# The first FFN matrix of a decoder layer in seven block products instead of eight

## The chip, the core and the metric

The kernel runs on one core of one Trainium2 chip. The metric is the device time of one run in microseconds (us); less is better. Each core has TensorE (matrix products into PSUM), VectorE, ScalarE, GpSimd and SyncE, which here issues the DMAs. PSUM has eight banks of 128 x 512 float32.

## The reference

One decoder layer on 512 tokens with 1024 features: a mixer with two groups of heads, and behind it a SwiGLU feed-forward part with 2816 (22 x 128) hidden features. The change concerns the last block below, its first matrix `w_ffn_in` above all.

```
for layer in range(DEPTH):                       # DEPTH = 1
    mod = silu(c) @ w_ada + b_ada                # shift, scale, gate for mixer and FFN
    h = rmsnorm(x, norm_pre_mix) * (1 + sc_m) + sh_m
    proj = h @ w_in                              # HGRN2 heads, attention heads, indexer
    ...
    x = x + gt_m * rmsnorm(y, norm_post_mix)

    h = rmsnorm(x, norm_pre_ffn) * (1 + sc_f) + sh_f      # (512, 1024)
    gate, up = split(h @ w_ffn_in, 2)                     # (1024, 2 x 2816)
    y = (silu(gate) * up) @ w_ffn_out                     # (2816, 1024)
    x = x + gt_f * rmsnorm(y, norm_post_ffn)
```

## The kernel before

Each engine has its own instruction list, written out by hand; semaphores order them. Every large product is made from float32 data in three matmuls: a tensor is split into a high part (rounded to the matmul's reduced float32, type fp32r) and a low part (what is left), and high-high, high-low and low-high are added in PSUM. The low-low term is left out. ScalarE makes the high part of a weight tile (`split_hi`, L470), VectorE the low part (`split_lo`, L884), each from a raw tile of 128 x 1024 that SyncE has loaded into one of four slots (`w_raw`, `w_hi`, `w_lo`).

For the first FFN matrix the features lie transposed: `h_hi` and `h_lo` hold eight tiles (K) of 128 features x 512 tokens. A hidden tile of 128 features needs two weight tiles of 1024 x 128, one of gate and one of up. `fin_pass` does four such weight tiles, so two hidden tiles, in a pass: `feature_group` runs over the eight K tiles, and `feature_step` (L1472) issues three matmuls for each, 128 x 128 weights against 512 tokens, into one bank. There are 11 passes of 96 matmuls; the first is interleaved with the making of `h_hi` and `h_lo` and has lines of its own (L1971 to L1978). ScalarE takes Silu of the gate bank (L854), VectorE multiplies it with the up bank (`swiglu`, L1397) into `act`. In each of the first eight passes VectorE also adds one block of the modulation weights to a running sum (`add_tail`, L981 and L984), from a tile that SyncE loads between the weights (`load_tail`). Ahead of the last pass TensorE issues four matmuls that spread a row of gates over the partitions (`gate_rows`, L1693 and L1694), into banks 4 and 5.

The second FFN matrix follows (`row_tile`, L1493, then `last_rows`, L1511): now `act` is split into high and low parts by VectorE (`split_act`, L1424 and L1426), which lie in the places of `h_hi` and `h_lo`; the four first of these wait until the last pass has read the features there (`h_free`). GpSimd makes constants at the start and clears a few tiles; it has no work in the FFN.

Of the kernel before, what the change touches and what calls it, by code (L numbers as in the profile page):

```python
# [7 lines left out]
P = 128  # L31
D_MODEL = 1024
SEQ = 512
# [18 lines left out]
G_HG, G_ATT, G_OUT, G_FIN, G_FOUT = 8, 24, 36, 44, 88  # L52
# [11 lines left out]
SUM_AT = (0, 2, 1, 3)  # L64
LEVELS = 10
# [16 lines left out]
def build(nc, x, c, positions, w_ada, b_ada, norm_post_mix, norm_post_ffn, w_in, w_out, w_ffn_in, w_ffn_out, small_rows,  # L82
# [5 lines left out]
    with ctx:  # L88
# [7 lines left out]
        h_hi, h_lo = sb("h_hi", KT * SEQ, f32r), sb("h_lo", KT * SEQ, f32r)  # L96
# [5 lines left out]
        res = sb("res", 5376)  # L102
        score = sb("score", 1152)
# [5 lines left out]
        first_hi, first_lo = sb("first_hi", 1024, f32r), sb("first_lo", 1024, f32r)  # L109
        second_hi, second_lo = sb("second_hi", 1024, f32r), sb("second_lo", SEQ, f32r)  # L110
# [19 lines left out]
        def part(t, at, n=SEQ):  # L130
# [11 lines left out]
        h32 = [part(act, n) for n in (4096, 4608, 9728, 10752)]  # L142
# [27 lines left out]
        tail_slot = part(adaw, D_MODEL, D_MODEL)  # L170
        silu_g = [part(adaw, 0), part(adaw, SEQ)]

        start_slot = [part(adaw, 0, 2048), part(act, 4096, 2048), part(act, 6144, 2048), part(act, 8192, 2048),
                      part(act, 0, 2048), part(act, 2048, 2048), part(adaw, 0, 2048), part(act, 4096, 2048)]

# [13 lines left out]
        mix_zero, ffn_zero, mix_bias, ffn_bias = (sem(n) for n in ("mix_zero", "ffn_zero", "mix_bias", "ffn_bias"))  # L189
# [17 lines left out]
        ikc_mm, iksq_ok, ikv_mm, ikln, ikr_ok = (sem(n) for n in (  # L207
            "ikc_mm", "iksq_ok", "ikv_mm", "ikln", "ikr_ok"))
        ikn_step, ikn_ok, wt_mm, wt_ok = (sem(n) for n in ("ikn_step", "ikn_ok", "wt_mm", "wt_ok"))
# [15 lines left out]
        mix_hi_ok, mix_lo_ok = sem("mix_hi_ok"), sem("mix_lo_ok")  # L225
        xs_hi, xs_ok = sem("xs_hi"), sem("xs_ok")
        ysq_ok, yln_ok, yrs_ok, yt_ok, res_ok = (sem(n) for n in ("ysq_ok", "yln_ok", "yrs_ok", "yt_ok", "res_ok"))
        h_free = sem("h_free")
# [8 lines left out]
        def _(sp):  # L237
# [89 lines left out]
            def load_tail(k):  # L327
                wait_apart(sum_used, k + SUMS)
                sp.dma_start(tail_slot, w_ada[0][ds(k * P, P), 5 * D_MODEL:6 * D_MODEL]).then_inc(tail_loaded, 16)
# [14 lines left out]
            sp.wait_ge(mix_zero, 1)  # L344
            sp.dma_start(sum_gate_mix[0:1, :], b_ada[0:1, 2 * D_MODEL:3 * D_MODEL]).then_inc(mix_bias, 16)
# [35 lines left out]
            sp.wait_ge(ffn_zero, 1)  # L381
            sp.dma_start(sum_gate_ffn[0:1, :], b_ada[0:1, 5 * D_MODEL:6 * D_MODEL]).then_inc(ffn_bias, 16)
# [6 lines left out]
            with sp.Fori(0, KT) as i:  # L389
                load_fin(i)  # L390
                load_tail(i)
            with sp.Fori(KT, FT // 2) as i:
                load_fin(i)
# [1660 lines left out]
```

## Time and profile before

| | |
|---|---|
| median of 3 runs | 707.67 us (707.61 to 708.34) |
| span of the profiled execution | 706.5 us (nothing is recorded of what lies around it) |
| TensorE busy | 695.3 us, 98%, 3992 matmuls |
| weight loads (PEld) busy | 548.9 us, 78% |
| VectorE busy | 438.8 us, 62% |
| ScalarE busy | 296.4 us, 42% |
| GpSimd busy | 10.3 us, 1%, 37 instructions |
| read from HBM | 86.33 MB, 125 GB/s over the span |

Busy times are sums of instruction spans. A matmul's span holds its pipeline's latency, and spans of neighbours overlap; how fast TensorE goes is read from the distance between two starts. In the profile's lines an operand's type says f32 for both kinds of matmul, the plain one and the one on fp32r tiles; which it is follows from the tiles (`h_hi`, `w_lo` and the like are fp32r, `act` and `res` plain).

### The profile page before, as it was taken

The page shows a single profiled execution, that of the slowest core. Times are in us where ns is not written, and L with a number is a line of the kernel's source. Part 1 is how long each engine was busy: PE and PEld are TensorE (multiplying, and loading weights), DVE is VectorE, ACT ScalarE, POOL GpSimd, SP SyncE. Part 2 cuts the span into 40 slices and gives each one's busy share as a digit, 9 for nine tenths or more (in the row PEclk, how much of TensorE's full clock was granted, in tenths as well). Part 3 has the DMA queues.
Part 4 walks back from the last instruction along what each step waited for, and adds up shares of the span by engine and source line. Part 5 has one row for each costly group of instructions (what it writes and reads, how often), then busy time and mean ns, then how long its engine had stood idle before and what let it go on. Part 6 is the DMA issues. An engine that isn't in the chain of part 4 may idle for free.

```text
span 706.5 us, 11098 instructions
## 1 busy us (share of the span) xinstructions
PE 695.3 (98%) x3992; PEld 548.9 (78%) x3992; DVE 438.8 (62%) x822; ACT 296.4 (42%) x474; POOL 10.3 (1%) x37
## 2 busy tenths in 40 slices
PE   8999999999999999999999999999999999999996
PEld 6576577777777788787888888888888888888885
DVE  4778998889898998888743234333333255334444
ACT  7367544554535335638743423334323131122123
POOL 4000000000000000000000000000000000000000
PEclk9999999999999999999999999999999999999999
DMA  9962222222225658287133555324633314332102
GB/s 286 357 200 70 60 69 83 60 89 60 61 61 171 187 166 310 97 299 199 52 114 79 143 148 148 93 81 123 178 99 97 101 59 149 97 112 89 59 16 105
DMA packets 97702, 88.85 MB, mean 126 GB/s; under 512 B 2735, under 2 KB 86787, under 8 KB 97670
## 3 DMA queue, kind: packets, MB, share of 16 engines
q1 hardware_dynamic: 97670, 88.44, 41.6%
q8 instruction: 18, 0.29, 0.2%
q14 instruction: 14, 0.11, 0.1%
HBM read 86.33 MB, written 2.10 MB: 125 GB/s over the span
## 4 chain that ended last, share of the span: by engine, by line
PE 65%; DVE 2%; issue 0%; DVEq 0%; ACT 0%
PE ps L1472 37%; PE ps L1493 17%; PE ps L1511 6%; PE ps L1832 1%; PE ps L1812 1%; PE ps L1971 1%; PE ps L1978 1%; PE ps L1532 1%; PE ps L1973 1%; PE ps L1825 0%; DVE w_lo L884 0%; DVE act L1259 0%; DVE act L975 0%; DVE res L1264 0%; DVE act L1262 0%
## 5 line engine op out<-in xcount | busy, mean ns | idle before, releaser
L1472 PE MATMUL ps<-h_hi,w_hi 128*128 128x512 f32 x560 | 226.2, 404 | 0.0
L1472 PE MATMUL ps<-h_hi,w_lo 128*128 128x512 f32 x560 | 218.6, 390 | 0.0
L1472 PE MATMUL ps<-h_lo,w_hi 128*128 128x512 f32 x560 | 218.3, 390 | 0.0
L884 DVE TENSOR_TENSOR w_lo<-w_raw,w_hi 128x1024 fp32r<-128x1024 f32 (+1 forms) x108 | 128.0, 1187 | 94.0 <-ACT w_hi L470 93.5
L470 ACT ACTIVATE w_hi<-w_raw 128x1024 fp32r<-128x1024 f32 (+1 forms) x108 | 110.4, 1029 | 108.9 <-PE ps L1493 85.2
L1472 PEld LDWEIGHTS ps<-h_hi,w_hi 128*128 128x128 f32 x560 | 105.2, 188 | 26.4 <-issue 4.7
L1472 PEld LDWEIGHTS ps<-h_hi,w_lo 128*128 128x128 f32 x560 | 105.1, 188 | 22.6
L1472 PEld LDWEIGHTS ps<-h_lo,w_hi 128*128 128x128 f32 x560 | 105.3, 188 | 20.6 <-issue 0.7
L854 ACT ACTIVATE adaw<-ps 128x512 f32<-128x512 f32 x22 | 13.2, 598 | 135.2 <-PE ps L1472 134.2
L1493 PE MATMUL ps<-w_hi,h_hi 128*128 128x512 f32 x176 | 69.6, 396 | 0.0
L1493 PE MATMUL ps<-w_hi,h_lo 128*128 128x512 f32 x176 | 68.5, 389 | 0.0
L1493 PE MATMUL ps<-w_lo,h_hi 128*128 128x512 f32 x176 | 68.5, 389 | 0.0
L1397 DVE TENSOR_TENSOR act<-adaw,ps 128x512 f32 (+1 forms) x22 | 15.1, 688 | 56.9 <-PE ps L1472 56.9
L1424 DVE CAST h_hi<-act 128x512 fp32r (+1 forms) x22 | 9.4, 426 | 56.8 <-PE ps L1493 53.7
L1493 PEld LDWEIGHTS ps<-w_hi,h_hi 128*128 128x128 f32 x176 | 33.0, 188 | 7.2 <-issue 0.2
L1493 PEld LDWEIGHTS ps<-w_lo,h_hi 128*128 128x128 f32 x176 | 33.1, 188 | 7.1 <-issue 0.2
L1493 PEld LDWEIGHTS ps<-w_hi,h_lo 128*128 128x128 f32 x176 | 33.0, 188 | 6.8
L1179 DVE MAX8 top<-score 128x8 f32<-128x256 f32 (+2 forms) x48 | 25.4, 551 | 5.4 <-PE ps L1756 5.4
L1184 DVE MATCH_REPLACE8 score<-top,score 128x256 f32<-128x256 f32 (+2 forms) x48 | 25.9, 543 | 0.0
L1511 PE MATMUL ps<-w_hi,h_hi 128*128 128x512 f32 x64 | 24.9, 389 | 0.0
L1511 PE MATMUL ps<-w_lo,h_hi 128*128 128x512 f32 x64 | 24.9, 389 | 0.0
L1511 PE MATMUL ps<-w_hi,h_lo 128*128 128x512 f32 x64 | 24.9, 389 | 0.0
(282 smaller groups left out, 786.9 us busy)
## 6 DMA issues: line engine op xcount, KB each, us to landing
w_raw<-in_w_ffn_in SPq DMA_DIRECT2D x44, 512.0 KB, 5.7
w_raw<-in_w_in SPq DMA_DIRECT2D x28, 512.0 KB, 4.0
w_raw<-in_w_ffn_out SPq DMA_DIRECT2D x22, 512.0 KB, 3.5
adaw<-in_w_ada SPq DMA_DIRECT2D x12, 512.0 KB, 4.1
act<-in_w_ada SPq DMA_DIRECT2D x12, 512.0 KB, 8.7
adaw<-in_w_ada SPq DMA_DIRECT2D x6, 1024.0 KB, 5.3
act<-in_w_ada SPq DMA_DIRECT2D x6, 1024.0 KB, 5.3
res<-in_x SPq DMA_DIRECT2D x8, 512.0 KB, 5.3
```

The costliest lines, as they stand in the source:

```text
L470: sc.activation(w_hi[slot][:, 0:n], w_raw[slot][:, 0:n], ACT.Copy).then_inc(hi_ok, 1)
L854: sc.activation(silu_g[u // 2], ps[u][:, :], ACT.Silu).then_inc(silu_done[u // 2], 1)
L884: V.tensor_tensor(w_lo[slot][:, 0:n], w_raw[slot][:, 0:n], w_hi[slot][:, 0:n].bitcast(f32), ALU.subtract).then_inc(lo_ok, 1)
L1179: V.max(top8[:, 8 * (t - 1):8 * t], sc_t[t]).then_inc(top_max, 1)
L1184: V.match_replace(out=sc_t[t], in_to_replace=top8[:, 8 * (t - 1):8 * t], in_values=sc_t[t], imm_value=TAKEN).then_inc(top_rep, 1)
L1397: V.tensor_tensor(act[:, ds(i * 2 * SEQ + v * SEQ, SEQ)], silu_g[v], ps[2 * v + 1][:, :], ALU.mult).then_inc(act_ok[v], 1)
L1424: V.tensor_copy(h_hi[:, at], act[:, ds(k * SEQ, SEQ)]).then_inc(xs_hi, 1)
L1472: last = mm(ps[bank][0:rows, :], a, b, start=(k == 0 and n == 0), stop=(k == KT - 1 and n == 2))
L1493: last = mm(ps[2 * t + b][:, :], a, w, start=(first and n == 0), stop=(last_one and n == 2))
L1511: last = mm(ps[2 * t + b][:, :], a, w, start=False, stop=(n == 3 and m == 2))
L1532: return nc.tensor.transpose(ps[k][:, t * P:(t + 1) * P], xn[:, t * D_MODEL + k * P:t * D_MODEL + (k + 1) * P], ident[:, :])
L1812: mm(ps[bank][:, 0:P * (t + 1)], aq[:, t * P:(t + 1) * P], ak[:, 0:P * (t + 1)], start=True, stop=True).then_inc(lg_mm, 1)
```

## The change

For the hidden tiles 2 to 21 the product is done in a seven-product block form. The 2 x 2 blocks are: of the weights, gate and up by the two halves of K; of the features, the two halves of K by the two halves of the tokens (256 each). A tile's four result blocks (gate and up, each for two token halves) come out of seven products of 128 hidden features x 512 (half of K) x 256 tokens, where the plain form has eight. Each product is 4 K tiles x 3 matmuls of 256 columns.

The block form needs sums. GpSimd makes four sums of feature blocks, once (`feature_sum`, 128 x 1024 each), and four sums of weight blocks for each tile (`weight_sums`, 128 x 512 each). These are split into high and low parts like the weights themselves, so a tile now has 3.5 tiles of 1024 columns to split where it had two. The products go into four banks; one bank is read three times while it grows (`snap`, by ScalarE), and VectorE adds the copies to other banks (`gate_half` and the sums into `up`), takes the Silu tile and multiplies. Two hidden tiles alternate between banks 4 to 7 and 0 to 3. To have room, the eight float32 feature tiles are kept apart (`h32`), the split feature sums and later the split `act` lie where `score`, `bias`, `rope` and `adaw` were (`ht_hl`), and some semaphores are merged. The gate rows move into the last tile, ahead of its seventh product. The first pass stays as it was.

The core of the diff:

```diff
-            def load_fin(i):
-                for u, (tile, half) in enumerate(((0, 0), (0, 1), (1, 0), (1, 1))):
-                    wait_apart(lo_ok, i * 4 + (G_FIN - 3 + u))
-                    load_cols(w_ffn_in, i * 256 + (half * D_FF + tile * P), P, u)
+            def load_win(i):
+                for v in range(2):
+                    for half in range(2):
+                        wait_apart(lo_ok, i * 8 + (G_WIN - 13 + 4 * v + half))
+                        load_fin(i, v, half)
...
+            def weight_sums(i, v, last_two):                      # GpSimd
...
+                    pool.wait_ge(lo_ok, i * 8 + (G_WIN - 10 + 4 * v + last_two))
+                if not last_two:
+                    pool.wait_ge(w_loaded[2 * v + 1], i * 16 + (U_FIN[2 * v + 1] * 16 + 16))
+                    pool.tensor_tensor(s1, up_w[:, 0:QUART], up_w[:, QUART:2 * QUART], ALU.add).then_inc(s_ok, 1)
+                    pool.wait_ge(w_loaded[2 * v], i * 16 + (U_FIN[2 * v] * 16 + 16))
+                    pool.wait_ge(s_ok, i * 8 + (4 * v - 7))
+                    pool.tensor_tensor(s2, s1, gate_w[:, 0:QUART], ALU.subtract).then_inc(s_ok, 1)
+                else:
+                    pool.tensor_tensor(s3, gate_w[:, 0:QUART], up_w[:, 0:QUART], ALU.subtract).then_inc(s_ok, 1)
+                    pool.wait_ge(s_ok, i * 8 + (4 * v - 6))
+                    pool.tensor_tensor(s4, gate_w[:, QUART:2 * QUART], s2, ALU.subtract).then_inc(s_ok, 1)
...
+            def win_tile(i, v, next_hi):                          # ScalarE
...
+                snap(p1, 0)
+                next_hi(0)
...
+                snap(u2, 0)
...
+                snap(p5, 2)
+                next_hi(1)
...
+                snap(u3, 0)
+                next_hi(2)
...
+                sc.activation(tile, tile, ACT.Silu).then_inc(silu_done[v], 1)
+                next_hi(3)
...
+            def win_tile(i, v, next_lo, last=False):              # VectorE
...
+                gate_half(0, 1, p1)
+                next_lo(0)
...
+                next_lo(1)
...
+                V.tensor_tensor(up[:, HALF:SEQ], u3, p5, ALU.add).then_inc(up_sum, 1)
...
+                gate_half(1, 2, u2)
...
+                next_lo(2)
...
+                V.tensor_tensor(up[:, 0:HALF], ps[bank + 3][:, 0:HALF], u3, ALU.add).then_inc(up_sum, 1)
+                next_lo(3)
...
+                V.tensor_tensor(tile, tile, up[:, :], ALU.mult).then_inc(act_ok[v], 1)
...
+            def product(bank, slot, half, features, start=False):  # TensorE
+                moving, at, step = features
+                for k in range(4):
+                    wh, wl = (w[slot][:, (4 * half + k) * P:(4 * half + k + 1) * P] for w in (w_hi, w_lo))
+                    hh, hl = (moving[:, n, at + k * step:at + k * step + HALF] for n in range(2))
+                    for n, (a, b) in enumerate(((wh, hh), (wh, hl), (wl, hh))):
+                        last_mm = mm(ps[bank][:, 0:HALF], a, b, start=(start and k == 0 and n == 0),
+                                     stop=(k == 3 and n == 2), skip_group_check=not start)
...
+            def win_tile(i, v, first=False, last=False):
+                x, w, z, y = (4 - 4 * v + b for b in range(4))
+                te.wait_ge(lo_ok, i * 8 + (G_WIN - 7 + 4 * v))
+                te.wait_ge(act_ok[v], i)
+                product(x, 0, 0, b11, True).then_inc(snap_mm, 1)
+                product(w, 0, 1, b21, True).then_inc(group_done, 1)
...
+                te.wait_ge(snap_ok, i * 8 + (4 * v - 7))
+                product(x, 1, 0, t2).then_inc(snap_mm, 1)
+                product(z, 1, 1, t1, True).then_inc(group_done, 1)
...
+                te.wait_ge(snap_ok, i * 8 + (4 * v - 6))
+                product(x, 2, 0, t3).then_inc(snap_mm, 1)
+                te.wait_ge(snap_ok, i * 8 + (4 * v - 5))
+                product(z, 2, 1, b22).then_inc(group_done, 1)
...
+                product(y, 3, 0, t4, True).then_inc(group_done, 1)
```

## Rows read from the trace of the kernel before

**Rows 1.** The page's chain that ended last, by line.
```profile
PE ps L1472 37%; PE ps L1493 17%; PE ps L1511 6%; PE ps L1832 1%; PE ps L1812 1%; PE ps L1971 1%; PE ps L1978 1%; PE ps L1532 1%; PE ps L1973 1%; PE ps L1825 0%; DVE w_lo L884 0%; DVE act L1259 0%; DVE act L975 0%; DVE res L1264 0%; DVE act L1262 0%
```

**Rows 2.** Busy time by stretch: passes 1 to 10; then clock, DMA share, GB/s.
```profile
361.90:579.90 218.00, 218.00 (x964) 180.50 (x963) 76.09 (x84) 72.13 (x77) 0.00 (x0) 1.00 0.41 116
```

**Rows 3.** Timeline of TensorE (start, length): pass 1, pass 2, second matrix.
```profile
362.29 0.39 PE L1472 MATMUL ps<-h_hi,w_hi 128*128 128x512 f32 x1
...
384.05 0.39 PE L1472 MATMUL ps<-h_hi,w_hi 128*128 128x512 f32 x1
...
580.79 0.39 PE L1493 MATMUL ps<-w_hi,h_hi 128*128 128x512 f32 x1
```

**Rows 4.** TensorE's groups by shape: count, busy us, mean ns, idle before.
```profile
L1472 PE MATMUL ps<-h_hi,w_hi 128*128 128x512 f32 x560 | 226.2, 404 | 0.0
L1472 PE MATMUL ps<-h_hi,w_lo 128*128 128x512 f32 x560 | 218.6, 390 | 0.0
...
L1832 PE MATMUL ps<-res 128*128 128x128 f32 x80 | 9.6, 275 | 0.0
...
L1768 PE MATMUL ps<-act 128*128 128x256 f32 x16 | 4.2, 385 | 0.0
```

**Rows 5.** Timeline of TensorE: two merged runs of plain matmuls.
```profile
117.43 1.02 PE L1768 MATMUL ps<-act 128*128 128x256 f32 x4
...
234.26 2.39 PE L1832 MATMUL ps<-res 128*128 128x128 f32 x20
```

**Rows 6.** Weight loads by shape, L1472.
```profile
L1472 PEld LDWEIGHTS ps<-h_lo,w_hi 128*128 128x128 f32 x560 | 105.3, 188 | 20.6 <-issue 0.7
```

**Rows 7.** ScalarE's groups by shape.
```profile
L470 ACT ACTIVATE w_hi<-w_raw 128x1024 fp32r<-128x1024 f32 x100 | 104.9, 1056 | 101.0 <-PE ps L1493 85.2 <-DMA w_raw<-in_w_ffn_in 14.1 <-PE ps L1472 1.5
...
L738 ACT ACTIVATE h_hi<-mix 128x512 fp32r<-128x512 f32 x8 | 4.7, 621 | 3.1 <-DVE mix L1328 3.1
...
L709 ACT ACTIVATE res<-ps 128x256 f32<-128x256 f32 x8 | 3.1, 386 | 1.5 <-PE ps L1730 1.5
```

**Rows 8.** VectorE's groups by shape.
```profile
L884 DVE TENSOR_TENSOR w_lo<-w_raw,w_hi 128x1024 fp32r<-128x1024 f32 x100 | 121.9, 1221 | 93.0 <-ACT w_hi L470 92.7
L1426 DVE TENSOR_TENSOR h_lo<-act,h_hi 128x512 fp32r<-128x512 f32 x22 | 15.2, 692 | 0.8
...
L1217 DVE TENSOR_TENSOR act<-act 128x256 f32<-128x256 f32 x32 | 13.4, 419 | 0.0
...
L1397 DVE TENSOR_TENSOR act<-adaw,ps 128x512 f32 x16 | 11.0, 688 | 41.8 <-PE ps L1472 41.8
...
L984 DVE SCALAR_TENSOR_TENSOR res<-adaw,silu_k,res 128x1024 f32<-128x1024 f32 x8 | 10.3, 1285 | 1.0
```

**Rows 9.** GpSimd's groups by shape.
```profile
L453 POOL COPY block_masks<-block_masks 32x192 f32<-32x192 f32 x3 | 1.0, 339 | 0.2
...
L431 POOL TENSOR_SCALAR dup<-dup 64x128 f32<-64x128 f32 x1 | 0.5, 526 | 0.1
L428 POOL COPY dup<-ident 64x64 f32<-64x64 f32 x2 | 0.5, 229 | 0.1
```

**Rows 10.** The page's DMA issues: count, size, median us to landing.
```profile
w_raw<-in_w_ffn_in SPq DMA_DIRECT2D x44, 512.0 KB, 5.7
```

**Rows 11.** Timeline of VectorE: the last scaled feature tile.
```profile
344.74 0.81 DVE L992 TENSOR_SCALAR act<-ps,scale_ffn,mod 128x512 f32<-128x512 f32 x1
```

**Rows 12.** Timeline of GpSimd and VectorE together, 6.6 to 8.9 us.
```profile
6.61 0.80 DVE L936 TENSOR_SCALAR act<-res,rstd 128x1024 f32<-128x1024 f32 x1 [6.61 <-ACT rstd L501]
6.64 0.22 POOL L445 TENSOR_SCALAR_AFFINE_SELECT block_masks<-block_masks 32x32 f32<-32x32 f32 x1
6.91 0.54 POOL L442 MEMSET block_masks<- 32x16 f32 x1
...
8.06 0.10 POOL L442 MEMSET block_masks<- 32x16 f32 x1
8.12 0.75 DVE L936 TENSOR_SCALAR act<-res,rstd 128x1024 f32<-128x1024 f32 x1 [0.72 <-ACT rstd L501]
8.23 0.71 POOL L443 TENSOR_SCALAR_AFFINE_SELECT block_masks<-block_masks 32x32 f32<-32x32 f32 x1
```

More of the change, by code:

```diff
@@ L141, in build @@
         junk_x = part(res, 4096, 1024)
-        h32 = [part(act, n) for n in (4096, 4608, 9728, 10752)]
+        h32_all = part(act, 7168, KT * SEQ)
+        h32 = [part(h32_all, k * SEQ) for k in range(KT)]
+        ht_32 = [part(act, n, 4 * HALF) for n in (4096, 5120, 6144, 3072)]
         junk, junk_rows = part(act, 5120, 1024), part(act, 8704, 1024)
@@ L464, in _ @@
+            feature_sum(0)
+            feature_sum(1)
+            weight_sums(1, 0, False)
+            feature_sum(2)
+            weight_sums(1, 0, True)
+            feature_sum(3)
+            weight_sums(1, 1, False)
+            weight_sums(1, 1, True)
+            with pool.Fori(2, PAIRS) as i:
+                for v in range(2):
+                    weight_sums(i, v, False)
+                    weight_sums(i, v, True)
         @block.scalar
@@ L856, in _, with first_silu, feature_sum_hi @@
-            with sc.Fori(0, KT + 1) as i:
-                fin_pass(i)
+            def first_silu(v):
+                sc.wait_ge(group_done, G_FIN + 2 * v + 1)
+                sc.activation(act[:, v * SEQ:(v + 1) * SEQ], ps[2 * v][:, :], ACT.Silu).then_inc(silu_done[v], 1)
+            def feature_sum_hi(n):
+                sc.wait_ge(ht_32_ok, n + 1)
+                if n == 3:
+                    sc.wait_ge(group_done, G_WIN)
+                    out, src = (t.rearrange("p (k s) -> p k s", k=4) for t in (h_hi[:, 0:4 * SEQ], ht_32[3]))
+                    out = out[:, :, HALF:SEQ]
+                else:
+                    out, src = part(ht_hi, ht_place[n], 4 * HALF), ht_32[n]
+                sc.activation(out, src, ACT.Copy).then_inc(ht_hi_ok, 1)
@@ L866, in _ @@
+            for k in range(FT // 4 * 4, FT):
+                split_hi(k % 4, U_FOUT[k % 4] + k // 4, G_FOUT - 3 + k)
             for t in range(TT):
@@ L1483, in feature_group, with row_tile @@
                         te.wait_ge(hlo_ok, h_count + k + 1)
-                    feature_step(k, slot, bank, rows, freeing and k < 4)
-            def row_tile(slot, x_slot, t, first=False, last_one=False):
+                    feature_step(k, slot, bank, rows)
+            def row_tile(slot, x_slot, t, first=False, x=(h_hi, h_lo)):
                 at = x_slot * SEQ + t * P
-                xh, xl = h_hi[:, at:at + P], h_lo[:, at:at + P]
+                xh, xl = (half[:, at:at + P] for half in x)
                 for b in range(2):
@@ L1995, in _ @@
+            first_pass()
+            win_tile(1, 0, first=True)
+            win_tile(1, 1)
+            with te.Fori(2, PAIRS - 1) as i:
+                win_tile(i, 0)
+                win_tile(i, 1)
+            win_tile(PAIRS - 1, 0)
+            win_tile(PAIRS - 1, 1, last=True)
+            x_act = (ht_hi, ht_lo)
             te.wait_ge(lo_ok, G_FOUT + 1)
             te.wait_ge(xs_ok, KT + 1)
-            te.wait_ge(act_ok[0], FT // 2)
-            for t in (0, 2, 3, 1):
+            for t in (3, 2, 0, 1):
```

463 lines of the change are left out of this document (296 added, 167 removed).

## The prediction

> **What bounds the kernel now.** I read the page's chain of waits first, then the busy time by stretch, then the timeline of TensorE, then the groups by shape. The chain names TensorE on helper lines: L1472, which issues every matmul of the input projections and of the first FFN matrix, is the largest entry at 37% [rows 1]. The stretch of the first FFN matrix behind its first pass, 361.9 to 579.9 us, shows TensorE busy for 218.00 of 218.00 us at clock 1.00, which is the 2.4 GHz level; VectorE is busy 76 us, ScalarE 72 us, GpSimd not at all [rows 2]. So this stage ends when TensorE has issued its matmuls, and any other engine has to be late by a lot before it costs anything.
>
> What TensorE issues there is even. Pass 1 starts at 362.29 us and pass 2 at 384.05 us: 21.76 us for 96 matmuls, 0.2267 us each [rows 3]. Ten passes (960 matmuls) are 217.6 us, and with four gate matmuls (0.91 us) they reach the first matmul of the second matrix at 580.79 us [rows 3]. The spans of 390 to 404 ns in the groups are latency and overlap; the start-to-start distance is what counts [rows 4].
>
> **What the change removes and adds on TensorE.** Tiles 2 to 21 of the 22 feature tiles (20 of them) each took 48 matmuls of 512 columns, gate and up together. Now each takes seven products x 4 blocks of K x 3 (high-high, high-low, low-high) = 84 matmuls of 256 columns, 1680 in all. The columns fall by an eighth (960 x 512 to 1680 x 256), but the number of matmuls and of weight loads rises by three quarters. So the price of one 256-column matmul decides, and the trace has none of this split fp32 kind: break-even is 217.6 / 1680 = 0.1295 us.
>
> Its bounds from rows: (a) If everything in 0.2267 us scales with the columns, it is 0.1133. (b) At 2.4 GHz 512 columns are 0.2133 us, so 0.0134 us of the 0.2267 are something else; if that is per matmul, it is 0.1067 + 0.0134 = 0.120. Plain fp32 matmuls of 256 columns start 0.212 us apart (four take 1.02 us, the last span is 0.385; a third of the rest), which is two sweeps of 256 columns (0.2133) with nothing on top [rows 4, 5]. The extra 0.0134 is therefore not the price of streaming a column in general, which speaks for (b); nothing excludes (a). (c) The weight load is the danger. One shows 188 ns [rows 6], and if it were exposed for each matmul, the stage would take 1680 x 0.188 = 316 us. Against that stand the 20 attention matmuls with 128 columns: 2.39 us less the last span of 0.275 is 0.111 us from one to the next, each with its own 128-column load [rows 4, 5]. Loads of this size thus flow at 0.111 us, beside a stream that is itself two sweeps of 128 columns, 0.107 us. That is close to what a 256-column matmul asks for, and it gives a floor of 0.111. I take 0.120: 1680 x 0.120 = 201.6 us, a saving of 16.0 us. At 0.1133 the saving is 27.3 us, at 0.111 it is 31.1 us.
>
> **The other engines, per tile of 84 x 0.120 = 10.1 us.** ScalarE: three high parts of 1024 columns and one of 512, four copies of 256 columns out of PSUM, one Silu: 3 x 1.056 + 0.62 + 4 x 0.386 + 0.62 = 5.95 us [rows 7]. VectorE: three low parts of 1024 and one of 512, four sums of 256, one product of 512: 3 x 1.221 + 0.69 + 4 x 0.42 + 0.69 = 6.7 us; the modulation sum adds 1.285 us to every second tile of the first 16 [rows 8]. Both fit under 10.1 us. They also stay out of TensorE's way: a product that adds to a bank waits for the copy of that bank, and each time the product in between (12 x 0.120 = 1.44 us) covers the copy's 0.386 us. Queued behind those copies on ScalarE are the high parts, whose low parts TensorE needs most of a tile later. The two sets of four banks alternate, so the drain of one tile lies beside the next.
>
> GpSimd: four sums of 128x512 per tile. No row has one. From the copies (0.229 us for 64 columns, 0.339 for 192) it would be 0.61 us; from the one arithmetic instruction, 0.526 us for 128 columns, less about 0.2 us of start, 1.5 us [rows 9]. I take 1.5, the nearer kind: 6.0 us per tile, also under 10.1. The four feature sums are twice as long, about 2.8 us each. The last scaled feature tile is written at 345.6 us in this trace [rows 11] and the first seven-product tile starts at 362.3; two feature sums before and eight instructions behind that point come to about 17 us, and the last of them (the operand of the seventh product) is wanted only six products later, 8.6 us into the tile. So the start is covered, if tightly; if the cover were gone, TensorE would wait a few us, once.
>
> Weights: the bytes are the same. The four first-FFN loads of a pass still take 5.7 us each to land [rows 10], but a raw tile now has to serve GpSimd too: load, two sums, high and low part, two more sums, high and low part, roughly 5.7 + 3.0 + 2.3 + 3.0 + 2.3 = 16.3 us per slot, against two tiles of TensorE, 20.2 us. Covered, with 4 us to spare. The renamed semaphores, the eight separate feature buffers (which drop two waits) and the moved gate rows cost nothing that I can see: the gate rows are the same four matmuls, and TensorE has other work on both sides. At the end, the last tile's VectorE queue (gate scaling 2 x 0.69, two act splits of about 1.1 each) reaches bank 3 some 5.0 us after the sixth product, when TensorE, with gate rows, seventh product and two row tiles, is 5.1 us on. I cost that at zero.
>
> **Sum.** The profiled span is 706.5 us; the median of the runs shown, 707.67, is 1.2 us above it. 706.5 - 16.0 = 690.5 for the span, 691.7 us as a run.
>
> **Rivals.** First, GpSimd and VectorE hinder each other. In this trace GpSimd instructions that overlap a VectorE TENSOR_SCALAR stretch until it ends: a MEMSET takes 0.54 us where the next takes 0.10, and an AFFINE_SELECT 0.71 us, ending at 8.94 where the VectorE instruction ends at 8.87; one that began 0.03 us behind VectorE's start kept its 0.22 us [rows 12]. If the same holds between a GpSimd sum and a VectorE instruction with two SBUF inputs, both share one budget: low parts, the SBUF sum, the product, 3 x 1.221 + 0.69 + 0.42 + 0.69 = 5.46 us, plus 0.64 for the modulation sum, plus four GpSimd sums. At 1.5 us a sum this is 12.1 us for 16 tiles and 11.5 for four: 239 us where 217.6 were, so 729 us. It decides against the change from (10.88 - 5.97) / 4 = 1.23 us a sum; at 0.61 us it costs nothing (8.4 us). The rows show it only for other VectorE instructions, and the budget counts whole spans, though neighbours on VectorE overlap a little; so I hold this rival for weaker than the forecast. The Trainium skill has it as a rule (SBUF: State Buffer, section on who interferes with whom): a VectorE instruction with two SBUF inputs contends with a GpSimd instruction that reads SBUF, and whichever starts second is blocked; the overlaps in the trace fit that rule but do not show this pair. Its GPSIMD Engine Reference (section 3.1) gives 4497 ns for a sum of 2048 columns, an estimated 1.12 us for 512; by that the shared budget would be 10.5 us a tile and the time about 700 us.
>
> Second, the surcharge scales: 0.1133 us, saving 27.3, 680.4 us. For it: half the work, half the time; against it the two-sweep rows.
>
> Third, part of the saving is lost to waits (GpSimd sums late, loads late, copies late): a tile between 10.1 and 10.9 us, 692 to 706 us.
>
> Fourth, weight loads are exposed: at 0.188 us a matmul, 98 us slower; the 128-column rows speak against it.
>
> **Chances.** TensorE-bound at about 0.120: 0.44. TensorE-bound at 0.111 to 0.114: 0.17. Some of the saving lost to waits: 0.15. All of it lost, within 0.2% (1.4 us, about what a measurement here can tell from no change): 0.04. Slower, nearly all of it by GpSimd and VectorE in each other's way or late sums: 0.20. Faster is thus 0.76. The likeliest case gives 691.7 us, by itself 688 to 695. The range 680 to 712 takes in the scaling surcharge below and the start of the slower case above; beyond it I leave about 0.03 below and 0.13 above.
>
> **What would show it.** Right: 256-column matmuls 0.120 us apart, tiles 10.1 us apart, TensorE without gaps from 362 to about 565 us. A distance of 0.113 shows the first bound instead. The lock would show as low parts of 1024 columns well over 1.22 us, or GpSimd sums over their usual span, with TensorE idle behind a low part or a copy. Late weights would show as GpSimd or ScalarE idle behind the load. The prediction is wrong if the distance is not 0.120, or if tiles are longer than 84 of them.

## The result, and the profile after

The changed kernel takes 699.46 us (698.24 to 701.65, four runs) against 708.0 us of the kernel before on the same chip: a ratio of 0.9877, 95% interval 0.9859 to 0.9894. It is 1.2% faster, by a little over half of the 16.0 us forecast. 691.7 us was forecast, by itself 688 to 695, with a range of 680 to 712.

The profiled execution was the slowest of the four (span 699.9 us, mean clock 0.994; the others 696.5 to 698.0 us at 0.995 to 0.999). Its chain of waits has TensorE in front as before [rows 1]; what has come up in it is VectorE with two kinds of low parts, of weights (L1017) and of features (L1131):

```profile
PE ps L2175 28%; PE ps L1672 17%; PE ps L1653 6%; PE ps L1690 6%; PE ps L2011 1%; PE ps L1991 1%; DVE w_lo L1017 1%; DVE h_hl L1131 1%; PE ps L2004 0%; DVE act L1125 0%; PE ps L1711 0%; DVE w_lo L1545 0%; ACT h_hl L586 0%; DVE act L1390 0%; DVE act L1108 0%
```

The busy time by stretch of the kernel after: first pass, seven-product tiles, second matrix. The columns are the stretch and its length, then busy us (count) of TensorE, its weight loads, VectorE, ScalarE and GpSimd, then the granted clock, DMA share and GB/s.

```profile
340.47:371.47 31.00, 26.43 (x96) 19.57 (x97) 30.97 (x22) 16.03 (x21) 21.94 (x10) 0.89 0.22 68
371.47:574.84 203.37, 202.76 (x1686) 202.38 (x1684) 198.04 (x202) 115.60 (x182) 128.86 (x75) 1.00 0.43 125
574.84:699.93 125.09, 119.87 (x530) 98.95 (x528) 57.45 (x80) 30.04 (x48) 0.00 (x0) 0.99 0.26 86
```

The same three stretches of the kernel before:

```profile
339.94:362.29 22.35, 22.35 (x97) 17.94 (x98) 13.38 (x18) 17.16 (x21) 0.00 (x0) 1.00 0.24 71
362.29:580.79 218.50, 218.50 (x965) 180.93 (x964) 76.09 (x84) 71.76 (x76) 0.00 (x0) 1.00 0.41 115
580.79:706.45 125.66, 119.84 (x529) 98.91 (x527) 56.60 (x76) 28.78 (x47) 0.00 (x0) 0.99 0.27 88
```

The stretch that the change rewrote went from 218.50 to 203.37 us, 15.1 of the 16.0 us expected; TensorE is still the engine without gaps there [rows 2], but for one of 0.6 us that gate_later below explains. The first pass, whose instructions on TensorE did not change, went from 22.35 to 31.00 us. That is 8.65 us, and with 0.5 us later at its start and 0.6 us less behind the tiles it accounts for the span: 706.5 + 0.5 + 8.65 - 15.1 - 0.6 = 699.9.

The timeline of TensorE after shows the price of a matmul, here in the first tile (a line x2 holds two matmuls):

```profile
372.91 0.40 PE L2175 MATMUL ps<-h_hl,w_hi 128*128 128x256 f32 x2
373.15 0.28 PE L2175 MATMUL ps<-h_hl,w_lo 128*128 128x256 f32 x1
373.27 0.40 PE L2175 MATMUL ps<-h_hl,w_hi 128*128 128x256 f32 x2
```

Three matmuls from 372.91 to 373.27 us are 0.120 us each. Eighteen of the 20 tiles take 10.08 us.

The same timeline at the end of the first pass has the four waits of TensorE, in brackets, and behind the last one matmuls 0.43 us apart (358.73 to 359.16) that were 0.227 us apart before [rows 3]:

```profile
345.96 0.50 PE L2156 MATMUL ps<-h_hl,first_hi 128*128 128x512 f32 x1 [0.21 <-DVE h_hl L1131]
...
351.00 0.50 PE L2156 MATMUL ps<-h_hl,first_hi 128*128 128x512 f32 x1 [1.42 <-DVE h_hl L1131]
...
354.41 0.50 PE L2156 MATMUL ps<-h_hl,first_hi 128*128 128x512 f32 x1 [0.37 <-DVE h_hl L1131]
...
357.71 1.22 PE L1653 MATMUL ps<-h_hl,w_hi 128*128 128x512 f32 x2 [2.57 <-DVE w_lo L1017]
358.73 0.63 PE L1653 MATMUL ps<-h_hl,w_lo 128*128 128x512 f32 x1
359.16 1.05 PE L1653 MATMUL ps<-h_hl,w_hi 128*128 128x512 f32 x2
```

TensorE waits for VectorE's low parts of the features (L1131) and of the first pass's weights (L1017). VectorE, timeline after:

```profile
347.48 6.87 DVE L1131 TENSOR_TENSOR h_hl<-act,h_hl 128x512 fp32r<-128x512 f32 x4
354.28 5.60 DVE L1017 TENSOR_TENSOR w_lo<-w_raw,w_hi 128x1024 fp32r<-128x1024 f32 x2
```

and before, the same four low parts:

```profile
345.46 2.49 DVE L998 TENSOR_TENSOR h_lo<-act,h_hi 128x512 fp32r<-128x512 f32 x4
```

GpSimd beside it, timeline after (L496 are the feature sums, L508 and L511 the first two weight sums):

```profile
347.64 2.76 POOL L496 TENSOR_TENSOR act<-act 128x1024 f32<-128x1024 f32 x1 [2.29 <-DVE act L1125]
350.75 1.35 POOL L508 TENSOR_TENSOR mix<-w_raw 128x512 f32<-128x512 f32 x1 [0.35 <-DMA w_raw<-in_w_ffn_in]
352.25 1.56 POOL L511 TENSOR_TENSOR mix<-mix,w_raw 128x512 f32<-128x512 f32 x1
353.77 2.81 POOL L496 TENSOR_TENSOR act<-act 128x1024 f32<-128x1024 f32 x1
```

Four low parts that took 2.49 us take 6.87 us while GpSimd makes three sums; two of 1024 columns take 5.60 us instead of 2.4 [rows 8].

**The first theory**, then: a GpSimd sum and a VectorE instruction with two SBUF inputs take turns, one whole instruction at a time (the first rival of the prediction), but it costs TensorE in the first pass, where VectorE is on TensorE's path, and not in the tiles. Of the 8.65 us, 2.9 are the fallen clock (TensorE's level of 1.2 GHz; the granted clock is 0.50 from 357.7 to 361.0 us): the last 48 matmuls of the pass take 371.47 - 357.71 = 13.8 us instead of 48 x 0.227 = 10.9. The other 5.8 lie at the waits: 5.2 above the usual 0.23 us between starts, the rest in the matmuls right behind them. **Its rival:** ScalarE and VectorE have longer lists there, and the order of the lists, not GpSimd, makes the low parts late. A second question is how much room the tiles have.

In a tile the turns can be read instruction by instruction, timeline after of both engines:

```profile
432.41 1.34 POOL L508 TENSOR_TENSOR mix<-w_raw 128x512 f32<-128x512 f32 x1 [3.84 <-DVE w_lo L1545]
432.51 0.41 DVE L1570 TENSOR_TENSOR act<-ps,mix 128x256 f32 x1
432.85 1.98 DVE L1545 TENSOR_TENSOR w_lo<-mix,w_hi 128x1024 fp32r<-128x1024 f32 x1
...
433.83 2.16 POOL L511 TENSOR_TENSOR mix<-mix,w_raw 128x512 f32<-128x512 f32 x1
434.75 0.41 DVE L1590 TENSOR_TENSOR ada_rows<-ps,mix 128x256 f32<-128x256 f32 x1
435.09 1.45 DVE L1545 TENSOR_TENSOR w_lo<-w_raw,w_hi 128x512 fp32r<-128x512 f32 x1
```

The sum of 432.41 ends at 433.75; the low part that began at 432.85 ends 1.08 us behind that, at 434.83; the next sum, begun at 433.83, ends 1.16 us behind *that*. A span of 1.98 or 2.16 us thus holds a wait of 0.9 or 1.0. The two VectorE instructions with one input in PSUM (L1570, L1590) keep their 0.41 us. Without the wait a sum of 512 columns is about 1.2 us on GpSimd.

### The profile page after: what moved, and what is told of

Read it like the earlier page. It is cut to its first block, busy times and chain, and to the rows that moved or that the text cites. A ratio compares the mean times of both kernels' runs of the same rounds, so it can differ in the third digit from the quotient of the medians.

```text
span 699.9 us, 13262 instructions
## 1 busy us (share of the span) xinstructions
PE 684.1 (98%) x4712; PEld 572.6 (82%) x4712; DVE 579.1 (83%) x946; ACT 340.5 (49%) x581; POOL 161.1 (23%) x121
## 4 chain that ended last, share of the span: by engine, by line
PE 61%; DVE 4%; issue 1%; ACT 1%; DVEq 0%; ACTq 0%
PE ps L2175 28%; PE ps L1672 17%; PE ps L1653 6%; PE ps L1690 6%; PE ps L2011 1%; PE ps L1991 1%; DVE w_lo L1017 1%; DVE h_hl L1131 1%; PE ps L2004 0%; DVE act L1125 0%; PE ps L1711 0%; DVE w_lo L1545 0%; ACT h_hl L586 0%; DVE act L1390 0%; DVE act L1108 0%
## 5 line engine op out<-in xcount | busy, mean ns | idle before, releaser
L1653 PE MATMUL ps<-h_hl,w_hi 128*128 128x512 f32 x480 | 158.9, 412 | 2.6 <-DVE w_lo L1017 2.6
L2175 PE MATMUL ps<-h_hl,w_hi 128*128 128x256 f32 x640 | 116.1, 283 | 0.0
L1653 PEld LDWEIGHTS ps<-h_hl,w_hi 128*128 128x128 f32 x480 | 86.9, 191 | 25.5 <-issue 5.5
L2175 PEld LDWEIGHTS ps<-h_hl,w_hi 128*128 128x128 f32 x640 | 100.0, 192 | 0.2
L1653 PE MATMUL ps<-h_hl,w_lo 128*128 128x512 f32 x240 | 95.1, 396 | 0.0
L2175 PE MATMUL ps<-h_hl,w_lo 128*128 128x256 f32 x320 | 90.6, 283 | 0.0
L1672 PE MATMUL ps<-w_hi,ht_hl 128*128 128x512 f32 x288 | 88.8, 389 | 0.0
L2175 PE MATMUL ps<-ht_hl,w_hi 128*128 128x256 f32 x480 | 87.4, 283 | 0.6 <-ACT mix L941 0.6
L1017 DVE TENSOR_TENSOR w_lo<-w_raw,w_hi 128x1024 fp32r<-128x1024 f32 (+1 forms) x68 | 82.3, 1213 | 4.4 <-ACT w_hi L537 3.9
L2175 PEld LDWEIGHTS ps<-ht_hl,w_hi 128*128 128x128 f32 x480 | 74.9, 192 | 0.8 <-ACT mix L941 0.8
L2175 PE MATMUL ps<-ht_hl,w_lo 128*128 128x256 f32 x240 | 67.9, 283 | 0.0
L2175 PEld LDWEIGHTS ps<-h_hl,w_lo 128*128 128x128 f32 x320 | 61.4, 192 | 0.0
L1653 PEld LDWEIGHTS ps<-h_hl,w_lo 128*128 128x128 f32 x240 | 45.7, 190 | 10.3
L941 ACT ACTIVATE mix<-ps 128x256 f32<-128x256 f32 x80 | 30.6, 382 | 33.9 <-PE ps L2175 31.3
```

The lines of the kernel that those rows point to most:

```text
L941: sc.activation(out, ps[bank + b][:, 0:HALF], ACT.Copy).then_inc(snap_ok, 1)
L1017: V.tensor_tensor(w_lo[slot][:, 0:n], w_raw[slot][:, 0:n], w_hi[slot][:, 0:n].bitcast(f32), ALU.subtract).then_inc(lo_ok, 1)
L1653: last = mm(ps[bank][0:rows, :], a, b, start=(k == 0 and n == 0), stop=(k == KT - 1 and n == 2))
L1672: last = mm(ps[2 * t + b][:, :], a, w, start=(first and n == 0), stop=False)
L2175: last_mm = mm(ps[bank][:, 0:HALF], a, b, start=(start and k == 0 and n == 0), stop=(k == 3 and n == 2), skip_group_check=not start)
```

## The experiments

Each was run beside the kernel before on the same chip; ratios are to that, and expectations stand as written before the run. The runs lie on several chips, so two of them are compared by their ratios.

**tiny_features.** GpSimd's feature sums cut down:

```diff
-                pool.tensor_tensor(ht_v[n], a, b, ALU.subtract).then_inc(ht_32_ok, 1)
+                pool.tensor_tensor(ht_v[n][:, 0:1, 0:16], a[:, 0:1, 0:16], b[:, 0:1, 0:16], ALU.subtract).then_inc(ht_32_ok, 1)
```

> The four feature sums on GpSimd are cut to 16 columns, so three products read unsummed features; all lists of instructions and waits stay. Theory of the lock: the first pass took 31.00 us here and 22.35 us before because GpSimd's feature sums (2.8 us each) hold up VectorE's low parts (four of 128x512 took 6.87 us where 2.49 did) and then TensorE's clock falls to the 1.2 GHz level. Then the first pass goes back to 22.4 to 24 us and the time to 691 to 694 us. Rival, order of the lists: the pass is late because ScalarE and VectorE have more splits and waits ahead of it; then it stays at 30 to 31 us and the time at 698 to 702 us.

692.84 us, ratio 0.9776 (0.9756 to 0.9796). The first pass is as before the change, at full clock, with every list in place:

```profile
340.10:362.41 22.31, 22.31 (x97) 17.95 (x97) 21.09 (x22) 16.15 (x21) 15.75 (x9) 1.00 0.31 95
```

The rival of the lists falls. The span, 690.8 us, is close to the forecast's 690.5.

**tiny_weights.** The four weight sums of a tile cut to 16 columns in the same way (`s1[:, 0:16]` and so on).

> GpSimd's four sums of weight blocks for each tile are cut to 16 columns, so four of the seven products read unsummed weights; the feature sums stay. Theory of the lock: VectorE's low parts in the tiles go back from 1.55 to 1.21 us and its busy share falls, but the 20 tiles still take 10.08 us each, since TensorE has no gaps there; of the first pass only the share of the two weight sums that lie among its low parts goes (2.9 us of GpSimd), so it takes 27 to 31 us; the time is 695 to 700 us. Rival, tiles that wait: if the sums cost TensorE anything behind the first pass, the tiles get shorter than 10.08 us, 8 us or more in all.

695.25 us, ratio 0.9806 (0.9786 to 0.9827). Its first pass and its tiles:

```profile
340.51:365.27 24.76, 23.12 (x96) 17.70 (x97) 24.73 (x22) 16.04 (x21) 17.27 (x10) 1.00 0.28 86
365.27:567.78 202.51, 202.51 (x1686) 202.33 (x1684) 141.33 (x202) 115.02 (x182) 26.28 (x75) 1.00 0.43 126
```

The tiles took 202.5 us with their gate rows, as expected, and VectorE was busy 141.3 us there instead of 198.0: 57 us of its busy time had been waiting for its turn, at next to no cost. The first pass was 24.76 us, shorter than expected: without the two weight sums, one wait of 1.8 us between two starts and one of 0.6 are left, and the clock stays at 1.00. So the weight sums alone cost the first pass nothing (tiny_features), the feature sums alone 2.4 us, both together 8.65, of which 2.9 are the clock: a delay falls into slack at first, and only what goes beyond it costs TensorE time.

**before_sums.** The kernel before, with only the sums of the start:

```diff
+            def extra_sum(n, at):
+                if at:
+                    pool.wait_ge(ffn_zero, at + 1)
+                pool.tensor_tensor(bias[:, 0:n], score[:, 0:n], rope[:, 0:n], ALU.subtract).then_inc(ffn_zero, 1)
...
+            extra_sum(1024, 0)
...
+            extra_sum(1024, 1)
+            for at, n in enumerate((512, 512, 1024, 512, 512, 1024)):
+                extra_sum(n, at + 2)
```

> The kernel before, with only GpSimd's sums of the start added (four of 128x1024 and four of 128x512, of data that nobody uses, into a buffer that nobody reads), behind the same two waits for features as in the changed kernel. Theory of the lock: the first pass grows from 22.35 us towards 31 us, and the time from 707.7 to 712 to 717 us. Rival, order of the lists: nothing waits for these sums, so 707.7 us within 1 us.

716.78 us, ratio 1.0109 (1.0087 to 1.0131): 7.3 us more, from sums that nobody waits for. The first pass took 29.75 us at a clock of 0.94, and VectorE's timeline repeats the changed kernel's:

```profile
347.26 6.84 DVE L1012 TENSOR_TENSOR h_lo<-act,h_hi 128x512 fp32r<-128x512 f32 x4
354.03 5.60 DVE L898 TENSOR_TENSOR w_lo<-w_raw,w_hi 128x1024 fp32r<-128x1024 f32 x2
```

**before_fills and before_copies.** The same place, with other GpSimd instructions: three fills with zeros for each sum, or one copy.

```diff
-                pool.tensor_tensor(bias[:, 0:n], score[:, 0:n], rope[:, 0:n], ALU.subtract).then_inc(ffn_zero, 1)
+                for m in range(3 * at, 3 * at + 3):
+                    if m:
+                        pool.wait_ge(ffn_zero, m + 1)
+                    pool.memset(bias[:, 0:n], 0.0).then_inc(ffn_zero, 1)
...
-                pool.tensor_tensor(bias[:, 0:n], score[:, 0:n], rope[:, 0:n], ALU.subtract).then_inc(ffn_zero, 1)
+                pool.tensor_copy(bias[:, 0:n], score[:, 0:n]).then_inc(ffn_zero, 1)
```

> As the run before_sums, but in place of each of GpSimd's eight sums three fills of the same buffer with zeros (0.96 us each for 1024 columns by the trace's own fills), so about the same GpSimd time at the same place, with nothing read. Theory that the turns are taken over reading SBUF (the Trainium skill says so: SBUF: State Buffer, section on who interferes with whom, where a GpSimd instruction that only writes does not contend with a VectorE instruction of two SBUF inputs): VectorE's low parts stay at 0.68 us, the first pass at 22.3 us, the time within 1 us of the kernel before. Rival, any GpSimd instruction in SBUF holds VectorE up: low parts near 2 us, first pass 28 to 31 us, 6 to 9 us slower than the kernel before.

> As the run before_sums, but each of GpSimd's eight sums is a copy with one input of the same size. From this case's copies (0.23 us for 64 columns, 0.34 for 192) that is about 1.1 us for 1024 columns and 0.6 for 512, some 7 us in all in place of 17. Theory that one read operand is enough to take turns: each low part beside a copy waits up to 1 us, low parts of 128x512 at 1.2 to 1.7 us instead of 0.68, first pass 23 to 26 us, 1 to 4 us slower than the kernel before. Rival, only GpSimd instructions with two inputs hold VectorE up: first pass 22.3 us, no difference.

The fills: 708.41 us, ratio 1.0001 (0.9992 to 1.0011), first pass 22.34 us. GpSimd is busy throughout, and VectorE's four low parts take what they took in the kernel before:

```profile
345.87 12.46 POOL L467 MEMSET bias<- 128x1024 f32 x17 [0.63 <-DVE act L1007]
...
345.70 2.48 DVE L1013 TENSOR_TENSOR h_lo<-act,h_hi 128x512 fp32r<-128x512 f32 x4
```

So it is GpSimd's reading that takes the turn: the same four low parts take 6.84 us beside sums and 2.48 beside fills. The Trainium skill has this as a rule (SBUF — State Buffer, section on who interferes with whom): a VectorE instruction with two SBUF inputs contends with a GpSimd instruction that reads SBUF, not with one that only writes it. These runs agree with both halves.

The copies: 709.07 us, ratio 1.0006 (0.9997 to 1.0015). The low parts do wait for a GpSimd instruction with one read operand, but for less than forecast, 1.04 us each where 1.2 to 1.7 was expected:

```profile
347.23 4.16 DVE L1012 TENSOR_TENSOR h_lo<-act,h_hi 128x512 fp32r<-128x512 f32 x4
351.31 2.05 DVE L898 TENSOR_TENSOR w_lo<-w_raw,w_hi 128x1024 fp32r<-128x1024 f32 x1
```

but the first pass took 22.88 us, not 23 to 26, and the 1 to 4 us did not come. These five low parts lost 2.5 us (4.16 for 2.49, 2.05 for 1.23), TensorE 0.5: VectorE has about 2 us in hand there, and a delay costs TensorE only beyond that.

**five_sums.** How much room the tiles have:

```diff
-                    pool.tensor_tensor(s3, gate_w[:, 0:QUART], up_w[:, 0:QUART], ALU.subtract).then_inc(s_ok, 1)
+                    pool.tensor_tensor(s3, gate_w[:, 0:QUART], up_w[:, 0:QUART], ALU.subtract).then_inc(twice_ok, 1)
+                    pool.wait_ge(twice_ok, i * 2 + (v - 1))
+                    pool.tensor_tensor(s3, gate_w[:, 0:QUART], up_w[:, 0:QUART], ALU.subtract).then_inc(s_ok, 1)
```

> The changed kernel, with one of the four weight sums of each tile made twice (same place, same data, one wait for the first in between). From the trace: unblocked, a sum takes 1.2 us on GpSimd, a low part 1.1 (1024 columns) or 0.5 us (512), the product 0.5, the modulation sum 1.1; one after another these are 9.2 us for a tile without and 10.3 for one with the modulation sum, 9.75 on average where the two alternate, under TensorE's 10.08. Theory of a shared budget that is nearly used up: with a fifth sum 10.5 and 11.6 us, the 20 tiles take 215 to 220 us instead of 203.4, the time 711 to 717 us. Rival, GpSimd's idle time of some 3 us a tile is spare: tiles stay at 10.08 us and the time at 699.5.

716.86 us, ratio 1.0107 (1.0089 to 1.0125). The tiles took 222.95 us, a little over the 215 to 220 expected: the first two 11.9 and 12.7, and then they settled at 10.64 and 11.41 in turn. Two of them, 22.05 us, keep VectorE busy for 21.92; TensorE waits in between (chain of waits over the tiles: waiting line, total us, times, longest):

```profile
440.00:462.05 22.05, 20.92 (x171) 20.31 (x170) 21.92 (x21) 11.25 (x18) 18.11 (x11) 1.00 0.42 119
```

```profile
PE ps L2178 <- DVE w_lo L1548: 7.4, 11, 0.8
PE ps L2178 <- ACT mix L944: 4.6, 12, 1.3
```

GpSimd's idle time was not spare. With the fifth sums taken off again (2 x 1.2 us) the pair needs 19.65 us, against TensorE's 20.16: by this estimate the changed kernel's tiles have about 0.25 us each in hand.

The time alone understates the loss in the tiles, since the first pass took 26.10 us here, with the clock at 1.00, where the changed kernel's took 31.00 (busy time of the stretch, then one line of VectorE's timeline and one of GpSimd's):

```profile
340.91:367.01 26.10, 23.38 (x97) 17.63 (x98) 26.07 (x20) 16.15 (x21) 20.96 (x9) 1.00 0.27 81
347.92 5.78 DVE L1134 TENSOR_TENSOR h_hl<-act,h_hl 128x512 fp32r<-128x512 f32 x4
351.36 1.78 POOL L509 TENSOR_TENSOR mix<-w_raw 128x512 f32<-128x512 f32 x1 [0.52 <-DMA w_raw<-in_w_ffn_in]
```

The edit does not reach that far forward: the doubled sum starts behind TensorE's last wait. But a load let the third sum go 0.2 us later (8.35 us behind the first instead of 8.17), it took 1.78 us instead of 1.35, and the four low parts took 5.78 instead of 6.87. So the same sums cost the first pass 8.65 us in one execution and 3.75 in another. The likely reason, not shown by a run of its own, is the order in which the two engines happen to get their turns.

**warm.** 21 matmuls that nobody reads where TensorE waited:

```diff
+            def warm(count):
+                for _ in range(count):
+                    mm(ps[5][:, :], first_hi[:, 0:P], h_hi[:, 0:SEQ], start=True, stop=True)
...
+                    if pair >= 4:
+                        warm(7 if pair == 4 else 2)
                     for k in two:
                         te.wait_ge(hlo_ok, KT + k + 1)
...
+                warm(12)
                 for u in range(2, 4):
```

> The changed kernel, with 21 matmuls of 512 columns more on TensorE (7, 2 and 12, into a bank that nobody reads) where it waited in the first pass: 21 x 0.227 = 4.8 us of work for some 4.8 us of waiting (1.6 + 0.5 + 2.7 above the usual 0.23 between starts). Theory that waiting costs twice, once itself and once by the clock: of the 8.65 us that the first pass grew, 2.9 us are matmuls behind the waits at 0.43 us instead of 0.23. Then the first pass takes about 28 us at 2.4 GHz throughout, and the time is 696 to 698 us, with a smaller spread than the 698.2 to 701.7 of the changed kernel. Rival, the clock falls for another reason: some 12 matmuls are still 0.43 us apart, first pass 31 us, 699 to 702 us.

699.18 us (698.81 to 699.60), ratio 0.9861 (0.9846 to 0.9876), which the changed kernel's interval overlaps. The profile is as expected, with clock 1.00 and 28.32 us where the changed kernel had 0.89 and 31.00:

```profile
340.28:368.60 28.32, 28.07 (x117) 21.50 (x118) 28.29 (x21) 16.05 (x21) 19.42 (x9) 1.00 0.25 75
```

The time is above the 696 to 698 expected, by 1 to 3 us. In part the profiled execution of the changed kernel was simply its worst (the spread did shrink from 3.4 to 0.8 us). And the tiles gave 0.7 us back: seven of them took 10.10 to 10.45 us. VectorE had come no further when they began 2.9 us earlier, and by the estimate above it makes up only 0.25 us a tile. The clock's 2.9 us are what one execution lost: in before_sums and gate_later, where the clock fell too, the last 48 matmuls of the first pass took 12.5 and 12.6 us, 1.6 and 1.8 more than at full clock.

**late_sums.** The sums moved out of the first pass:

```diff
-                    pool.wait_ge(h32_even, 2)
-                    pool.wait_ge(h32_odd, 2)
+                    pool.wait_ge(lo_ok, G_FIN + 4)
```

> The changed kernel with one wait changed: GpSimd's first feature sum starts when VectorE has made the low parts of all features and of the first pass's weights (about 351 us), instead of when the first four scaled feature tiles are there (342.6 us). Theory of the lock: the first pass goes back to 22.4 to 23 us; the chain of sums (17 us) then ends at 368 us, and the last of them is wanted, as a high and a low part, at 371 us, so the first seven-product tiles wait 0 to 3 us in all; 691 to 696 us. Rival, the work has to be done anyway: what the first pass gains the first tiles lose, 698 to 700 us.

702.77 us, ratio 0.9908 (0.9893 to 0.9923): above both forecasts, and worse than the changed kernel. The first pass took 22.31 us, but the first tile 20.2 us. TensorE waited once, for ScalarE's copy out of PSUM:

```profile
374.38 0.77 PE L2174 MATMUL ps<-ht_hl,w_hi 128*128 128x256 f32 x2 [7.78 <-ACT mix L940]
```

ScalarE's list has the high parts of the third and fourth feature sum and of the tile's later weight blocks ahead of that copy, and GpSimd's chain, in turns with VectorE, reached 372.35 us instead of 368. The clock was 0.75 over that tile. The wait moved, and grew on the way.

**vector_features and vector_all.** `feature_sum` moves to VectorE, behind the low parts of the first pass, and in vector_all `weight_sums` too (`both_sums` calls it for a tile), at the end of each tile; in both the high part of the gate rows stands behind a copy, as in gate_later. The first part of the cut is from vector_features, the second from vector_all, where the weight sums of the first tile also stand between the feature sums.

```diff
             split_lo(G_FIN + 3, 3)
+            for n in range(4):
+                feature_sum(n)
             feature_sum_lo(0)
...
                 win_tile(i, 0, lambda u: win_lo(i, 1, u))
+                both_sums(i + 1, 0)
                 more(i)
                 win_tile(i, 1, lambda u: win_lo(i + 1, 0, u))
+                both_sums(i + 1, 1)
```

> The changed kernel with the four feature sums on VectorE, behind the low parts of the first pass (4 x 1.2 = 4.8 us more there; VectorE was idle 9.4 us in that stretch of the kernel before), the weight sums still on GpSimd; and the high part of the gate rows 1.0 us later in ScalarE's list, behind a copy out of PSUM that TensorE waited 0.8 us for. Theory of the lock: the first pass takes 22.4 to 23.5 us, 20 tiles 202.5 us, the time is 690 to 693 us. Rival, VectorE has no room: from 350 to 370 us it also has seven splits and GpSimd's eight weight sums in its way; then the first tiles wait 3 us or more, 695 us.

> As the run vector_features, and the weight sums on VectorE too, four at the end of each tile; GpSimd has no work in the FFN. From the spans without GpSimd beside them (start to start 1.14 us for 1024 columns, 0.60 for 512, 0.34 for 256) VectorE has 5.98 us of the tile itself, 4 x 0.60 = 2.4 us of sums and 1.35 us of modulation sum in every second of 16 tiles: 8.4 and 9.75 us against 10.08. Theory that the two engines take turns anyway, so that GpSimd's 1.2 us a sum buy nothing over VectorE's 0.6: tiles 10.08 us, first pass 22.4 us, 690 to 693 us, VectorE busy for less time than the 579 us of the changed kernel although it does more. Rival, VectorE's list gets too long: low parts late in the tiles with a modulation sum, tiles over 10.08 us, 695 us or more.

vector_features: 696.70 us, ratio 0.9824 (0.9811 to 0.9838), above both forecasts; the rival is the one that came. The first pass took 24.67 us with one wait of 2.2 us for a low part at its end, the first tile 11.67, and some later ones 10.1 to 10.3. The four feature sums took VectorE 8.05 us instead of 4.8, in turns with GpSimd's weight sums:

```profile
353.04 8.05 DVE L1620 TENSOR_TENSOR act<-act 128x1024 f32<-128x1024 f32 x4
```

vector_all: 692.61 us, ratio 0.9770 (0.9756 to 0.9783), the fastest version here, some 7 us below the changed kernel. Its first pass and its tiles:

```profile
341.71:364.71 23.00, 22.47 (x97) 17.75 (x97) 21.60 (x28) 16.59 (x22) 0.00 (x0) 1.00 0.31 92
364.71:567.49 202.78, 202.78 (x1684) 202.49 (x1685) 187.13 (x280) 115.62 (x182) 0.00 (x0) 1.00 0.43 126
```

VectorE does 84 instructions more, 78 of them in the tiles, and is busy less there, 187.1 us against 198.0. A sum of 512 columns takes it 0.68 us, 0.60 from one to the next:

```profile
371.71 0.68 DVE L1595 TENSOR_TENSOR mix<-w_raw 128x512 f32<-128x512 f32 x1
372.31 0.68 DVE L1597 TENSOR_TENSOR mix<-w_raw,mix 128x512 f32<-128x512 f32 x1
```

**gate_later.** One term that I had costed at nothing. In the changed kernel's 17th tile ScalarE's list has the high part of the gate rows (L988) ahead of a copy (L941):

```profile
535.03 1.04 ACT L988 ACTIVATE first_hi<-res 128x1024 fp32r<-128x1024 f32 x1
535.98 0.36 ACT L941 ACTIVATE mix<-ps 128x256 f32<-128x256 f32 x1
```

```diff
                 snap(u3, 0)
+                if between:
+                    between()
                 next_hi(2)
```

> The changed kernel with one edit: the high part of the gate rows (1.04 us of ScalarE) stands behind the last copy out of PSUM of a tile, no longer ahead of the first. In the changed kernel's trace TensorE waited for such a copy once, in the 17th tile (10.94 us instead of 10.08). Theory: that tile takes 10.08 us, 0.8 to 0.9 us less, too little for the runs' times to show beside the spread of the first pass (698 to 701 us). Rival, the wait comes from VectorE's list, with the copy only last in the chain: the tile stays at 10.9 us.

That tile took 10.08 us and all 20 with their gate rows 202.50 (203.37 before the edit); 699.16 us, ratio 0.9861 (0.9842 to 0.9880), not told apart from the changed kernel, as expected. The first pass was 29.88 us here, at a clock of 0.94.

**vector_early.** One line moved:

```diff
             feature_sum(3)
+            win_lo(1, 0, 0)
             feature_sum_lo(0)
             feature_sum_lo(1)
             first_swiglu(0)
-            win_lo(1, 0, 0)
```

> As the run vector_all, with the first low part of the first seven-product tile ahead of the low parts of two feature sums in VectorE's list. In the run vector_all TensorE waited for it at the end of the first pass (0.92 us between two starts instead of 0.23). Theory: first pass 22.3 us, 20 tiles 202.5 us, span 690, run 691.5 to 692.3. Rival: the feature sums' low parts are late in their place and the first tile grows by as much, 692.6.

692.95 us, ratio 0.9776 (0.9763 to 0.9790), no gain. The first pass took 23.09 us: TensorE waited as long, now for the product that stood behind the moved low part:

```profile
363.82 0.48 PE L2175 MATMUL ps<-h_hl,w_hi 128*128 128x256 f32 x2 [0.63 <-DVE act L1485]
```

## Why the prediction was right, and where it was not

**The price of a matmul: right.** 0.120 us from start to start, so the surcharge of 0.0134 us is paid per matmul and doesn't shrink with the columns. 1680 of them are 201.6 us; with four gate matmuls 0.9 and the one late copy 0.9 this is the 203.4 us of the profile. The second rival (0.1133) and the fourth (loads of 0.188 us laid bare) are out: loads of 192 ns mean span lie under matmuls 0.120 us apart.

**"So the start is covered": the step that failed.** It asked when the feature sums are wanted and found them in time. It did not ask what they hold up while they are made. (Its count of the sums was off as well: of the eight up to the operand of the seventh product, one runs ahead of the last scaled tile and seven behind it. They were in time all the same, the last done at 364.3 us.) The first pass was left out of the sum, at 22.35 us; it took 31.00 in the profile. tiny_features and before_sums show that GpSimd's sums do this, the one by taking them out of the changed kernel (7 us back), the other by putting them into the kernel before (7 us lost); before_fills shows that it is their reading. The "few us, once" of a lost cover was the right form, for another reason and nearer nine us than a few.

**The first rival: right mechanism, wrong place.** The turns that it described are in the traces, for the pair that it named. What it read in [rows 12] was another kind of overlap: VectorE instructions with one SBUF input, beside a fill that reads nothing. Its price was too high for the tiles: with the 1.2 us that a sum takes, its whole spans give 10.9 us in 16 tiles and 10.3 in four, 215 us in all, where they took 203.4. From start to start VectorE needs less than by whole spans, as the prediction said, and by five_sums the tiles pass with about 0.25 us to spare. I held the rival for the weaker case and did not see that the same turns applied, to low parts that TensorE waits for one by one, with some 2 us in hand once (before_copies) and not 0.25 us in every tile to recover in. A mechanism that is entered as a rival for one stage has to be tried on every stage where both engines work.

**The third rival** gave 692 to 706 us, where the time lies, but put the waits into the tiles, at 10.1 to 10.9 us each; 18 tiles are at 10.08.

**The signs and the range.** Neither sign that the prediction gave for being wrong came (matmuls 0.120 us apart, tiles of 84 of them but for the 17th), and still half of the saving went: both signs look at the tiles, the loss lies ahead of them. The sign that it gave for the lock did come, in the first pass. That 699.46 us lies in the range is luck as far as the cause goes: the part above 695 was there for waits in the tiles and for the start of the slower case.

**The other engines.** ScalarE 5.8 us a tile (115.6 / 20; 5.95 expected). VectorE without GpSimd beside it 7.1 us (tiny_weights, 141.3 / 20; 6.7, and 1.285 in 8 tiles of 20, make 7.2). GpSimd 1.2 us a sum instead of 1.5. The estimate of 1.12 from the Trainium skill (GPSIMD Engine Reference, section 3.1) was nearer, but the 700 us worked out by it fit the result by accident, since 18 of 20 tiles took 10.08 us and not the 10.5 that they stand on. Loads landed in 4.3 us (5.7 before [rows 10]) and TensorE never waited for one: right. GpSimd did stand idle behind loads, the sign given for late weights, without a cost to TensorE in the tiles. The gate rows "cost nothing that I can see": 0.9 us, by the order of ScalarE's list. The end of the last tile at zero: right, no wait there.

**What stays open.** What the first pass and its fallen clock cost in a typical run: the profiles show 26.10 us (five_sums), 29.88 (gate_later) and 31.00 with GpSimd's sums at the same place, and the changed kernel's runs without a profile show only spans 1.9 to 3.4 us shorter, at mean clocks of 0.995 to 0.999. The 0.6 us that the second matrix gained is in all versions with the new tiles; no run takes its order of row tiles apart. vector_all still has 0.65 us of the first pass to win, and where vector_early looked it was not.

## What to carry to other kernels

When work is given to an idle engine, list what that engine shares with the others before counting its time as free: a GpSimd instruction that reads SBUF and a VectorE instruction with two SBUF inputs count as one queue, and there VectorE does the same sum in half the time. A busy share then hides waiting (VectorE 198 us, of which 57 were turns), so compare an instruction's span with its span elsewhere before calling an engine nearly full. Cost a change first where the path is short of slack, at the entry of a stage and not in its steady state: here the tiles came out to within 0.9 us, and half the gain went in the 31 us ahead of them.

## What the runs showed of the hardware that was not expected

A span of VectorE or GpSimd includes the wait for the other's turn (1.98 us for a low part that takes 1.08 on its own, 2.16 for a sum of 1.2), and such a wait appears nowhere as idle time. Reading decides: 12.5 us of fills by GpSimd left VectorE's low parts at 0.62 us each, copies brought the four to 4.16 us, sums to 6.84. TensorE's clock went to the 1.2 GHz level behind the waits of the first pass in the profiled executions of the changed kernel, before_sums and gate_later (12, 6 and 7 matmuls of 512 columns 0.43 us apart) and behind the wait of 7.8 us in late_sums (256 columns, 0.21 us apart). It stayed at 2.4 GHz in warm, with most of the waits filled by other matmuls.
